# The first four weight blocks behind each norm get places of their own and are split ahead of it

**Profile.** The page is one execution under the profiler, slowest core; times in us unless marked ns, Lnnn a source line. Parts: engine busy times, 40 slices in busy tenths (PEclk is TensorE's granted clock), DMA queues, the critical chain, the costliest instruction groups (busy, mean ns, idle before and its releaser), DMA issues.

```text
span 1677.2 us, 20695 instructions
## 1 busy us (share of the span) xinstructions
PE 1653.6 (99%) x8327; PEld 1387.6 (83%) x8327; DVE 655.5 (39%) x1064; ACT 596.2 (36%) x909; POOL 706.9 (42%) x395
## 2 busy tenths in 40 slices
PE   9999999999999999999999999998999999999998
PEld 7888888898888888898888888897768988888887
DVE  4111111267665776657121211167763612121122
ACT  4222222247445564436221222257573422222220
POOL 4453444445572352116443444354321644344432
PEclk9999999999999999999999999999999999999999
DMA  7333233333222444123333243242111433324322
GB/s 208 91 98 101 77 112 100 88 116 103 70 64 64 126 140 137 51 63 101 101 92 97 82 116 92 88 132 64 45 32 53 112 101 101 89 81 119 95 82 76
DMA packets 296520, 157.57 MB, mean 94 GB/s; under 512 B 5233, under 2 KB 293098, under 8 KB 296426
## 3 DMA queue, kind: packets, MB, share of 16 engines
q1 hardware_dynamic: 296426, 156.26, 32.4%
HBM read 154.14 MB, written 2.10 MB: 93 GB/s over the span
## 4 chain that ended last, share of the span: by engine, by line
PE 90%; DVE 4%; ACT 4%; issue 1%; POOL 0%; DMA 0%; DVEq 0%; SPq 0%; ACTq 0%
PE bank L505 22%; PE bank L506 22%; PE bank L509 22%; PE bank L549 2%; PE bank L548 2%; PE bank L553 2%; PE bank L2788 2%; PE bank L2324 1%; PE bank L2318 1%; PE bank L2319 1%; PE bank L534 1%; PE bank L528 1%; PE bank L529 1%; ACT res L1033 1%; PE bank L2776 1%
## 5 line engine op out<-in xcount | busy, mean ns | idle before, releaser
L435 POOL TENSOR_TENSOR wlo<-wraw,whi 128x1024 fp32r<-128x1024 f32 (+1 forms) x252 | 596.6, 2381 | 826.5 <-ACT whi L430 826.4
L505 PE MATMUL bank<-ahi,whi 128*128 128x512 f32 x1294 | 507.7, 392 | 0.0
L506 PE MATMUL bank<-alo,whi 128*128 128x512 f32 x1294 | 503.8, 389 | 0.0
L430 ACT CAST whi<-wraw 128x1024 fp32r<-128x1024 f32 (+1 forms) x284 | 285.0, 1027 | 236.8 <-PE bank L509 153.5
L509 PE MATMUL bank<-ahi,wlo 128*128 128x512 f32 x1294 | 320.9, 389 | 0.0
L505 PEld LDWEIGHTS bank<-ahi,whi 128*128 128x128 f32 x1294 | 243.0, 188 | 51.3 <-issue 1.2
L506 PEld LDWEIGHTS bank<-alo,whi 128*128 128x128 f32 x1294 | 243.0, 188 | 51.2 <-issue 1.4
L509 PEld LDWEIGHTS bank<-ahi,wlo 128*128 128x128 f32 x1294 | 242.9, 188 | 50.4
L1612 DVE SCALAR_TENSOR_TENSOR hval<-gate,bank 128x512 f32<-128x512 f32 x66 | 45.4, 688 | 546.6 <-PE bank L509 539.4
L993 ACT ACTIVATE gate<-bank 128x512 f32<-128x512 f32 x66 | 39.5, 599 | 501.8 <-PE bank L509 496.6
L1621 DVE SCALAR_TENSOR_TENSOR res<-res,bank 128x512 f32<-128x512 f32 x80 | 54.1, 686 | 251.4 <-PE bank L509 179.0
(11 more groups left out here) (361 smaller groups left out, 2227.6 us busy)
## 6 DMA issues: line engine op xcount, KB each, us to landing
wraw<-in_ffn_w_gate SPq DMA_DIRECT2D x43, 512.0 KB, 3.8
wraw<-in_ffn_w_up SPq DMA_DIRECT2D x43, 512.0 KB, 3.8
wraw<-in_w_in SPq DMA_DIRECT2D x34, 512.0 KB, 3.9
wraw<-in_ffn_w_down SPq DMA_DIRECT2D x32, 512.0 KB, 3.7
wraw<-in_w_gate SPq DMA_DIRECT2D x22, 512.0 KB, 3.8
wraw<-in_w_up SPq DMA_DIRECT2D x22, 512.0 KB, 3.8
wraw<-in_w_out SPq DMA_DIRECT2D x16, 512.0 KB, 4.4
wraw<-in_w_down SPq DMA_DIRECT2D x16, 512.0 KB, 3.6
```

Source lines behind the costliest of these rows:

```text
L430: eng.copy(high_of(b)[:, 0:n], raw_of(b)[:, 0:n]).then_inc(hi_ready, 1)
L435: eng.tensor_tensor(low_of(b)[:, 0:n], raw_of(b)[:, 0:n], high_of(b)[:, 0:n], ALU.subtract).then_inc(LO[b][0], 1)
L505: eng.matmul(o, w, xhi[:, k, :], start=(k == 0), stop=False)
L506: eng.matmul(o, w, xlo[:, k, :], start=False, stop=False)
```

**Starting point.**

| | us |
|---|---|
| time, median of 3 (lowest to highest) | 1681.72 (1681.31 to 1683.2) |
| the profiled execution, its own time | 1679.79 |
| span of its profile | 1677.2 |
| TensorE (PE) busy | 1653.6 (99%) |
| GpSimd (POOL) busy | 706.9 (42%) |
| VectorE (DVE) busy | 655.5 (39%) |
| ScalarE (ACT) busy | 596.2 (36%) |

**Computes.**

```python
def first_block(...):
    h = _layer_norm(ALPHA * h + 0.5 * _swiglu(h, ffn1...), ln1_g, ln1_b)      # ln1
    mix = _token_mixers(h, w_in, ...)                                         # its first product: in
    h = _layer_norm(ALPHA * h + mix, ln2_g, ln2_b)
    xa = _memory_cross_attention(h, mem, ...)                                 # its last product: xo
    h = _layer_norm(ALPHA * h + xa, ln3_g, ln3_b)                             # ln3
    return _layer_norm(ALPHA * h + 0.5 * _swiglu(h, ffn2...), ln4_g, ln4_b)   # ln4

def second_block(x, ...):
    h = rmsnorm(x, norm1_g)                       # taken together with ln4
    proj = h @ w_in                               # in2
    ...
    x = x + concatenate([a, p]) @ w_out           # out2
    h = rmsnorm(x, norm2_g)                       # rms2
    return x + (silu(h @ w_gate) * (h @ w_up)) @ w_down
```

**Modification.** The first four blocks of the phase behind each of the four norms get places of their own in the arena for the high part (`early_hi`), and the third and fourth also for the raw block, in which the low part is made (`early_raw`, `early_lo`). Those two are loaded once block 0 of the old phase is done. ScalarE casts and GpSimd splits all four inside the tail of the old phase, in the order of `SPLITS`. The rings leave them out of their count. In the norm ScalarE's and VectorE's steps are reordered. At ln4 VectorE makes all low tiles, ScalarE all squares, and GpSimd adds them. TensorE asks for the statistics of the second half at tile 3 where it was 4, and no longer groups the low products of the second block. The clearing of `acc` in the mixer waits for block 3 where it was block 0.

```diff
+        take = region(WORK + 32 * KB)
+        hsq = take("hsq", [P, KD, T])
+        early_at = arena + WORK + 48 * KB + 4 * SKEW
+        early_raw = sb("early_raw", [P, 2, KD * P], at=early_at)
+        early_lo = sb("early_lo", [P, 2, KD * P], F32R, at=early_at)
+        early_hi = sb("early_hi", [P, 4, KD * P], F32R, at=early_at + 8 * KB)
...
         def lo_owner(b):
             if 0 <= b - phases["in2"].base < 4:
                 return POOL
-            return DVE if b == 1 or 0 <= b - phases["f3_up0"].base < 2 or b - phases["in"].base in (4, 5, 6) or (b % 2 and blocks[b][0].name in DVE_SPLITS) else POOL
+            if any(0 <= b - phases[nx].base < 4 for nx in ("in", "f2_up0", "f3_up0")):
+                return POOL
+            return DVE if b == 1 or b - phases["in"].base in (4, 5, 6) or (b % 2 and blocks[b][0].name in DVE_SPLITS) else POOL
+
+        NORM_AT = [(phases[ph], phases[nx]) for ph, nx in (
+            ("f1_down2", "in"), ("xo", "f2_up0"), ("f2_down2", "in2"), ("out2", "f3_up0"))]
+        EARLY_HI = {nx.base + i: i for _, nx in NORM_AT for i in range(4)}
+        EARLY_RAW = {nx.base + 2 + i: (i, n) for n, (_, nx) in enumerate(NORM_AT) for i in range(2)}
+        SPLITS = list(range(len(blocks)))
+        for ph, nx in NORM_AT:
+            p, x = ph.base, nx.base
+            SPLITS[p + 5:x + 4] = [x + 2, p + 5, x + 3, p + 6, p + 7, x, x + 1]
+        assert sorted(SPLITS) == list(range(len(blocks)))
+        HI = {b: n + 1 for n, b in enumerate(SPLITS)}
+        RAW_RING = [b for b in range(len(blocks)) if b not in EARLY_RAW]
+        HI_RING = [b for b in SPLITS if b not in EARLY_HI]
+        RAW_AT = {b: n for n, b in enumerate(RAW_RING)}
+        HI_AT = {b: n for n, b in enumerate(HI_RING)}
 
         LO = {}
-        for b in range(len(blocks)):
+        for b in SPLITS:
             own = (lo_pool, lo_dve)[lo_owner(b)]
...
         def load_block(eng, ph, j):
             b = ph.base + j
-            if b >= RAW:
-                eng.wait_ge(block_done, b - RAW + 1)
+            if b in EARLY_RAW:
+                return
+            n = RAW_AT[b]
+            if n >= RAW:
+                eng.wait_ge(block_done, RAW_RING[n - RAW] + 1)
             src = ph.src(j // 2, j % 2) if ph.kind == "up" else ph.src(j)
             dst = raw_of(b)[:, 0:ph.K * P].rearrange("p (k f) -> p k f", f=ph.width)
-            eng.dma_start(dst, src).then_inc(raw_ready[b % RAW], 16)
+            eng.dma_start(dst, src).then_inc(raw_ready[n % RAW], 16)
+
+        def load_early(eng, ph):
+
+            n = [x for x, _ in NORM_AT].index(ph)
+            nx = NORM_AT[n][1]
+            wait_block(eng, ph, 0)
+            for i in range(2):
+                src = nx.src(1, i) if nx.kind == "up" else nx.src(2 + i)
+                dst = early_raw[:, i, :].rearrange("p (k f) -> p k f", f=nx.width)
+                eng.dma_start(dst, src).then_inc(early_ready[i], 16)
 
...
                 for j in range(4 if ph.base == 0 else 0, ph.n):
+                    if j == 6 and any(ph is x for x, _ in NORM_AT):
+                        load_early(sp, ph)
                     load_block(sp, ph, j)
...
             def square_normed(h, k):
 
-                if k not in BY_POOL[h]:
-                    act.wait_ge(*HALVED["ln4"].normed.at(8 * h + k + 1))
-                    act.activation(hsq[:, k, COLS[h]], res[:, k, COLS[h]], ACT.Square).then_inc(rms1_sq_act, 1)
+                act.wait_ge(*HALVED["ln4"].normed.at(8 * h + k + 1))
+                act.activation(hsq[:, k, COLS[h]], res[:, k, COLS[h]], ACT.Square).then_inc(rms1_squares, 1)
...
-            def tail(ph, norm):
+            def tail(ph, nx, norm):
 
                 for j in range(4):
                     hi_stream(ph, j)
+                    if j in (1, 2):
+                        split_hi(act, nx.base + j + 1)
                     square_tile(ph, norm, j)
                 hi_stream(ph, 4)
                 for j in range(4, KD):
                     square_tile(ph, norm, j, 0)
+                    if j < 6:
+                        split_hi(act, nx.base + j - 4)
                 square_tile(ph, norm, 4, 1)
 
             def layer_norm_halves(ph, nx, norm):
-                tail(ph, norm)
+                tail(ph, nx, norm)
                 mean_square(norm, 0)
-                hi_stream(ph, 5)
                 rstd_half(norm, 0)
                 affine(norm, 0, 0)
                 affine(norm, 0, 1)
                 square_tile(ph, norm, 5, 1)
-                hi_stream(ph, 6)
+                affine(norm, 0, 2)
                 square_tile(ph, norm, 6, 1)
-                affine(norm, 0, 2)
                 affine(norm, 0, 3)
+                affine(norm, 0, 4)
                 square_tile(ph, norm, 7, 1)
-                affine(norm, 0, 4)
                 affine(norm, 0, 5)
-                hi_stream(ph, 7)
                 affine(norm, 0, 6)
+                mean_square(norm, 1)
                 affine(norm, 0, 7)
-                mean_square(norm, 1)
                 rstd_half(norm, 1)
-                hi_stream(nx, 0)
                 for k in range(KD):
                     affine(norm, 1, k)
 
...
             def two_norms_halves(ph, nx):
-                tail(ph, "ln4")
+                tail(ph, nx, "ln4")
                 mean_square("ln4", 0)
-                hi_stream(ph, 5)
                 rstd_half("ln4", 0)
                 affine("ln4", 0, 0)
                 affine("ln4", 0, 1)
                 square_tile(ph, "ln4", 5, 1)
-                hi_stream(ph, 6)
+                affine("ln4", 0, 2)
                 square_tile(ph, "ln4", 6, 1)
-                affine("ln4", 0, 2)
                 affine("ln4", 0, 3)
+                affine("ln4", 0, 4)
                 square_tile(ph, "ln4", 7, 1)
-                affine("ln4", 0, 4)
                 affine("ln4", 0, 5)
-                hi_stream(ph, 7)
                 affine("ln4", 0, 6)
+                mean_square("ln4", 1)
                 affine("ln4", 0, 7)
-                mean_square("ln4", 1)
-                for k in range(KD - 2):
-                    square_normed(0, k)
+                square_normed(0, 0)
+                square_normed(0, 1)
                 rstd_half("ln4", 1)
-                hi_stream(nx, 0)
-                for k in range(KD - 2, KD):
+                for k in range(2, KD):
                     square_normed(0, k)
                 for k in range(KD):
                     affine("ln4", 1, k)
-                    if k:
-                        square_normed(1, k - 1)
-                square_normed(1, KD - 1)
+                    square_normed(1, k)
                 late_rstd(0)
                 late_rstd(1)
 
...
-                    if norm == "ln4":
-                        made = s.lo_pool.base + h * HALF_MAKERS.count(POOL) + HALF_MAKERS[:k].count(POOL)
-                        pool.wait_ge(s.lo_pool.sem, made)
-                        link(pool.tensor_tensor(own_scaled[:, at], res[:, k, at], vcol(V_N1 + k).broadcast_to([P, HALF]), ALU.mult))
-                        pool.tensor_tensor(alo[:, k, at], own_scaled[:, at], ahi[:, k, at], ALU.subtract).then_inc(s.lo_pool.sem, 1)
-                        return
                     src = res[:, k, at] if norm in ("ln1", "ln3") else scaled_tile(k)[:, at]
                     pool.tensor_tensor(alo[:, k, at], src, ahi[:, k, at], ALU.subtract).then_inc(s.lo_pool.sem, 1)
 
-            def square_normed(h, k):
-
-                pool.wait_ge(*HALVED["ln4"].normed.at(8 * h + k + 1))
-                pool.tensor_tensor(hsq[:, k, COLS[h]], res[:, k, COLS[h]], res[:, k, COLS[h]], ALU.mult).then_inc(rms1_sq_pool, 1)
-
-            def tail(ph, nx, norm):
-
-                for j in range(6):
+            def add_square(h, k):
+
+                at = COLS[h]
+                pool.wait_ge(*square_made(h, k))
+                if k > 1:
+                    pool.wait_ge(rms1_sum, (KD - 1) * h + k - 1)
+                pool.tensor_tensor(hsq[:, 0, at], hsq[:, 0, at], hsq[:, k, at], ALU.add).then_inc(rms1_sum, 1)
+
+            def tail(ph, nx):
+
+                for j in range(5):
                     lo_stream(ph, j)
-                low(norm, 0, 1)
-                lo_stream(ph, 6)
-                for k in range(2, KD):
-                    low(norm, 0, k)
-                lo_stream(ph, 7)
-                lo_stream(nx, 0)
-                for k in range(KD):
-                    low(norm, 1, k)
+                    if j in (1, 2):
+                        pool_weights(pool, nx.base + j + 1)
+                for j in range(2):
+                    pool_weights(pool, nx.base + j)
+
+            def one_norm(ph, nx, norm):
+
+                tail(ph, nx)
+                for h in range(2):
+                    for k in range(KD):
+                        low(norm, h, k)
 
             def two_norms_halves(ph, nx):
 
-                for j in range(6):
-                    lo_stream(ph, j)
-                low("ln4", 0, 1)
```

(132 more changed lines are left out.)

7 lines of the change are left out of this document (removed).

**Estimate beforehand.** The prediction took the kernel as bound by TensorE, busy 1653.6 of 1677.2 us. Savings of 1.6 + 1.9 + 1.7 = 5.2 us, less half a microsecond, gave 4.7 us gained; it forecast 1677.0 us, range 1674.6 to 1680.8.

**Effect.** New time over old: 1.0079, so slower.

| | before | after |
|---|---|---|
| time, median (lowest to highest), us | 1682.26 (1681.31 to 1683.2) | 1695.77 (1693.26 to 1697.17) |
| profiled execution, its own time, us | 1679.79 | 1695.48 |
| span of its profile, us | 1677.2 | 1693.4 |
| TensorE (PE) busy, us | 1653.6 | 1660.7 |
| span less TensorE busy, us | 23.6 | 32.7 |

The ratio is 1.0079, with a 95% interval of 1.0061 to 1.0096: the change makes the kernel 13.5 us slower. In the two profiles the span grew by 16.2 us: TensorE stood still for 9.1 us more (32.7 - 23.6), and it was busy for 7.1 us more (1660.7 - 1653.6) although it runs the same 8327 products.

A forecast was written before the change was run, and what follows sets the result against it.

The forecast's parts named there:

- The terms of the gain: TensorE's waits at the norms (L2318, L2324, L2348, L2367), 6.3 us; expected to go: 1.6 + 1.9 + 1.7 = 5.2 us.
- The wait of 2.5 us behind the late factor: At L2734, behind two ScalarE weight casts of 1.89 us that stay in place; none of it counted as gain.
- What it costs elsewhere: Around the norms, the sum counted only half a microsecond given back against the 5.2 us saved.
- the half microsecond that it gave back: TensorE arriving earlier at the second half and the later accumulator clearing may cost this, leaving 4.7 us gained.
- GpSimd's split only as time that leaves the chain: Behind the ScalarE cast that follows the reciprocal root in the norm, GpSimd's split of 2.40 us goes.
- The other side: Early splitting crowds ScalarE and GpSimd before first-half statistics; norms start 2 us later, about 1685 us; slower over 0.2%: 0.07.

**Why the prediction was wrong.**

The prediction was 1677.0 us, in a range of 1674.6 to 1680.8; the kernel took 1695.77.

**The main cause.** A split is the subtraction that makes the low part of a weight block of 128x1024; the statistics of the first half (the first 256 of the 512 tokens) are ready when VectorE has added up every tile of the activations for these tokens. GpSimd's splits of the four early blocks were moved into the stretch in which VectorE adds up the first half, and an addition of VectorE whose two inputs lie in SBUF does not get through while GpSimd splits: 0.69 us become up to 2.88. In the changed kernel 19 of these additions at ln1, ln3 and ln4 began inside a split, more than half a microsecond ahead of its end, and all 19 ended 0.3 to 0.6 us behind it; in the kernel before it was 7. The sums came 5.3, 2.5 and 5.2 us late at the three norms, and TensorE waited 13.0 us for them. With these splits cut to 64 of 1024 columns and TensorE reading the high part in place of their result, loads, casts and order as changed, the kernel took 1674.6 us; with them put back behind the statistics of the first half, 1683.6; and the kernel before became 7.4 us slower, 1689.9, by four operations on GpSimd per norm that nobody reads. The Trainium skill says the same in "SBUF — State Buffer", section "Who interferes with whom": a VectorE instruction with two SBUF inputs contends with a GpSimd instruction that reads SBUF, and one blocks until the other has finished. By that rule, this case's trace agrees: a sum begun at 347.39 ended at 350.27, behind a split that ended at 349.73.

**The terms of the gain: right.** The prediction took 6.3 us of TensorE's waits at the norms and expected 5.2 us of them to go, by casts and splits that leave the norm. They fell to 1.3 us: 5.0 us gone. That TensorE came late to these places did not hide them: with the early splits cut short it was not held up, and 1.3 us were left there too, though GpSimd had less to do. The wait of 2.5 us behind the late factor (the factor of the RMS norm at ln4) was left out of the sum, and it stayed.

**What it costs elsewhere: the step that failed.** In its sum the prediction put at nothing what the early work does to the stretch that it moves into; the half microsecond that it gave back was for TensorE arriving earlier at the second half and for the later clearing of the accumulator. The runs showed 13.0 us of waits there and 7.1 us of a lower clock. The prediction booked GpSimd's split only as time that leaves the chain, and not as time that lands on VectorE. By busy time there seemed to be room: in the 28 us from 338 to 366 us before, at ln1, GpSimd was busy for 11.1 us and VectorE for 18.7. Whether the two can be busy together was not asked. The kernel before showed it at this very place, with sums of 2.46 and 2.88 us beside others of 0.69; the prediction uses no duration of VectorE from there.

**The other side: named, and mis-sized.** As the strongest way to a slower kernel the prediction said that the early splits crowd ScalarE and GpSimd ahead of the first half's statistics, so that TensorE waits there, 2 us per norm and 1685 us in all; it gave 7% to any slowdown of more than 0.2%. The wait came about where it said, but it named crowding and not that the two engines hold each other up, and it had two errors of size. The wait was 13.0 us over three norms and none at the fourth, whose sums take one addition per tile and not two; that this is the reason was not tried. And the clock was not counted: behind the stop of 5.3 us it was granted at 0.50 (1.2 GHz) for 4.4 us, and TensorE's busy time rose by 7.1 us in the whole run. The Trainium skill has the behaviour in "TensorE: Matmul & The Clock Gate", Part 1, "What's actually happening": an idle TensorE runs at 1.2 GHz and a busy one at 2.4; by that rule, the trace agrees (0.50 behind the stop, 1.00 from 380 us on). The balance is 13.0 us of new waits and 7.1 of a lower clock, less 5.0 us of old ones: 15.1 of the 16.2 us by which the profile's span grew. The last 1.1 us, idle time of TensorE, are not traced.

**ScalarE's part.** ScalarE cast an early block ahead of a square that VectorE waited for, and stood 1.7 us for that block's transfer. With the square first, the kernel took 1691.5 us, 4.3 less than 1695.8: a contribution, in a stretch that GpSimd had already filled. With the splits cut short the same delay (4.28 us of waiting ahead of the first sum) cost nothing, since VectorE had caught up before TensorE asked.

**Which part the split of the blame leaves open.** The adding of the late factor's squares by GpSimd, the other orders of steps inside the norms and the later clearing of the accumulator were not tried alone. The waits around the first and the last did not grow (2.5 us behind the late factor in both kernels; no wait of TensorE names either).

**What to carry to other kernels.**

Idle time of an engine is only room for more work if what it shares with its neighbours is idle too: ahead of moving work to GpSimd, list VectorE's two-input additions in that stretch and look for the same operation with two durations. Work moved off the critical path lands in front of some other chain; find the next instruction for which the bounding engine will wait, and count that chain's slack (here 1.16 us per tile) against what is moved in. A stop of TensorE can be charged twice, once as the wait and once as the clock behind it: all three stops of the changed kernel were (2.5 to 5.3 us), but of two stops of 2.1 us in the kernel before with four operations more on GpSimd per norm only the first was.

**What the runs showed of the hardware.**

- VectorE's 128x512 addition of two SBUF tensors took 0.69 us alone and 2.88 us when it began within half a microsecond of the start of a GpSimd split; the update `res<-res,bank`, one input in PSUM, took 0.67 us in the middle of such a split.
- It goes both ways: GpSimd's split of 128x1024 took 2.40 us alone, and 2.81 to 2.87 us when VectorE's additions stood between one split and the next.
- Four operations of about 2 us per norm on an engine that is busy 42% of the span, for which no other instruction waits, cost 7.4 us of 1682.5.
- With the three waits for the statistics gone, the kernel with the early places and casts took 1674.6 us, 0.46% less than the kernel before (0.31 to 0.61%), but GpSimd's early splits are nearly left out in it. With these splits whole and in their old places the early casts gained nothing (1683.6 us, 0.11% more than the kernel before). How much would be left with the splits done by a cheaper way was not tried.
